# Decay sums of a state-space scan: running sums made once per layer with heads on partitions, and spread by products on three row groups

### What is the reference?

```python
def ssd_scan(x, dt, a, bm, cm, h0):          # q = 128 tokens of a chunk
    xdt = x * dt[..., None]
    da = dt * a
    def step(h, inp):
        xc, dac, bc, cc = inp
        cum = jnp.cumsum(dac, axis=1)
        seg = cum[:, :, None, :] - cum[:, None, :, :]
        decay = jnp.exp(jnp.where(causal, seg, -jnp.inf))
        cb = jnp.einsum('bthn,bshn->btsh', cc, bc) * decay
        y = jnp.einsum('btsh,bshp->bthp', cb, xc)
        y = y + jnp.einsum('bthn,bhpn->bthp', cc, h) * jnp.exp(cum)[..., None]
        last = cum[:, -1]
        w_s = jnp.exp(last[:, None, :] - cum)
        h = h * jnp.exp(last)[:, :, None, None] + jnp.einsum('bshn,bshp->bhpn', bc * w_s[..., None], xc)
        return h, y
    h, ys = lax.scan(step, h0, (chunks(xdt), chunks(da), chunks(bh), chunks(ch)))
```

### Which lines change?

The running sums of all chunks are made once in each layer, ahead of the first chunk: `DA` is now the stationary operand (four chunks of eight heads, 32 columns) and the triangle the moving one, so that the sums come out with chunk and head on 32 partitions and the tokens along the row. This is done three times, for partitions 0 to 31, 32 to 63 and 64 to 95 of bank 4, and ScalarE copies all 96 rows to SBUF (`CUM_ROWS`, in the place of the cosines, which are not in use there). In each chunk a product then picks one row and spreads it: the stationary operand is a column of the identity, broadcast, on 32 partitions, and the moving one is `CUM_ROWS`. Products for bank 2 read the first row group, those for bank 3 the second, those for bank 4 the third, and the three kinds alternate in the instruction stream. The number of products in a chunk stays sixteen.

```diff
--- before.py
+++ after.py
@@ -357,6 +357,7 @@
         at[0] = hid_at
         HIDL = view(NHID - 1, TOK, parts=True)
         cos, sin = (slice(CONSTS[n][0], CONSTS[n][0] + TOK) for n in ("cos", "sin"))
+        CUM_ROWS = CONST[0:3 * 32, cos.start:cos.start + 2 * P + NS]
         HIDH = [HIDH[:, b, :] for b in range(NHID - 1)] + [CONST_PARTS[:, cos]]
         HID = [HID[:, b, :] for b in range(NHID - 1)] + [CONST[:, sin]]
         HIDL = [HIDL[:, b, :] for b in range(NHID - 1)] + [CONST_PARTS[:, sin]]
@@ -413,7 +414,7 @@
         k_turned, k_copied, k_used, k_fresh, k_kept = (sem(n) for n in (
             "keys_turned", "keys_copied", "keys_used", "fresh_keys_scored", "key_scores_kept"))
         ssd = {n: sem("ssd_" + n) for n in ("da", "cum", "seg", "ws", "turned", "taken", "scores", "sums", "near_decay", "decay",
-                                            "weighed", "y", "h", "state", "masked", "first_group")}
+                                            "weighed", "y", "h", "state", "masked", "first_group", "row_sums", "rows")}
         att = {n: sem("att_" + n) for n in ("scores", "inverted", "masked", "exp", "normed", "turned", "copied", "out",
                                             "out_read")}
         rms = {n: sem("gated_norm_" + n) for n in ("squared", "summed", "std", "inverse", "spread", "scaled")}
@@ -1054,6 +1055,16 @@
                 pe.matmul(bank(1, 512, slice(0, NS))[:, 136:144], c("block_s", NS), DA[0:NS, NCHUNK, :], start=True, stop=True
                           ).then_inc(ssd["cum"], 1)
 
+                for n in range(3):
+                    r = slice(32 * n, 32 * n + 32)
+                    for half in range(2):
+                        pe.matmul(bank(4, 512, r)[:, half * P:(half + 1) * P],
+                                  DA[:, 4 * half:4 * half + 4, :].rearrange("p c h -> p (c h)"), c("tri"), start=True, stop=True)
+                    mm = pe.matmul(bank(4, 512, r)[:, 2 * P:2 * P + NS],
+                                   DA[0:NS, NCHUNK - 3:NCHUNK + 1, :].rearrange("p c h -> p (c h)"), c("tri_s", NS),
+                                   start=True, stop=True)
+                mm.then_inc(ssd["row_sums"], 1)
+
                 def open_chunk(ch):
 
                     first, L = CHUNKS[ch]
@@ -1064,7 +1075,6 @@
                     for t in range(4):
                         mm = pe.transpose(bank(0, rows=rows)[:, t * P:(t + 1) * P], XBC[:, t, cols], c("ident"))
                     mm.then_inc(ssd["turned"], 1)
-                    tri = c("tri_s", L)[:, 0:L] if last else c("tri")
                     mask = CAUSAL16_S[rows, 0:L] if last else CAUSAL16
                     if ch == 0:
                         pe.wait_ge(pool_step, 3)
@@ -1072,15 +1082,26 @@
                         by_head = bank(3 + half - 1, 512, rows).rearrange("p (j t) -> p j t", t=P)[:, :, 0:L]
                         pe.matmul(by_head, IDENT16[rows, 0:L], mask.unsqueeze(1).broadcast_to([L, 4, L]),
                                   start=True, stop=False, skip_group_check=True)
-                    for h in range(SSD_HEADS):
-                        pe.matmul(bank(2 + h // 4, 512, rows)[:, (h % 4) * P:(h % 4) * P + L],
-                                  DA[rows, ch, h:h + 1].broadcast_to([L, L]), tri, start=False, stop=True,
-                                  skip_group_check=True)
+                    if ch == 0:
+                        pe.wait_ge(ssd["rows"], 1)
+
+                    def picked(r, h):
+
+                        one = r.start + (3 if last else ch % 4) * SSD_HEADS + h
+                        return c("ident")[r, one:one + 1]
+
+                    near, far, both = (slice(32 * n, 32 * n + 32) for n in ((0, 0, 2) if last else (0, 1, 2)))
+                    of_chunk = slice(ch // 4 * P, ch // 4 * P + L)
                     for j in range(4):
-                        for h in (j, 4 + j):
-                            r = slice((h // 4) * 64, (h // 4) * 64 + 64)
-                            mm = pe.matmul(bank(4, 512, r)[:, j * P:j * P + L],
-                                           DA[rows, ch, h:h + 1].broadcast_to([L, 64]), tri, start=True, stop=True)
+                        at = slice(j * P, j * P + L)
+                        pe.matmul(bank(2, 512, rows)[:, at], picked(near, j).broadcast_to([32, L]), CUM_ROWS[near, of_chunk],
+                                  start=False, stop=True, skip_group_check=True)
+                        pe.matmul(bank(3, 512, rows)[:, at], picked(far, 4 + j).broadcast_to([32, L]), CUM_ROWS[far, of_chunk],
+                                  start=False, stop=True, skip_group_check=True)
+                        for g in range(2):
+                            mm = pe.matmul(bank(4, 512, slice(64 * g, 64 * g + 64))[:, at],
+                                           picked(both, 4 * g + j).broadcast_to([32, 64]), CUM_ROWS[both, of_chunk],
+                                           start=True, stop=True)
                     mm.then_inc(ssd["sums"], 1)
                     pe.wait_ge(ssd["state"] if ch else ssd["seg"], max(ch, 1))
                     pe.matmul(bank(1, 512, rows)[:, 256:256 + L], XBC[0:SSD_STATE, 4, cols], XBC[0:SSD_STATE, 5, cols],
@@ -1561,6 +1582,8 @@
                         act.wait_ge(k_fresh, FRESH_TICKS.index(k) + 1)
                         copy(FRESH[:, FRESH_TICKS.index(k), :], bank(7, NS)).then_inc(k_kept, 1)
 
+                act.wait_ge(ssd["row_sums"], 1)
+                copy(CUM_ROWS, bank(4, 2 * P + NS, slice(0, 96))).then_inc(ssd["rows"], 1)
                 act.wait_ge(ssd["seg"], 1)
                 act.activation(WS[:, 0:NCHUNK, :], WS[:, 0:NCHUNK, :], ACT.Exp)
                 act.activation(WS[0:NS, NCHUNK, :], WS[0:NS, NCHUNK, :], ACT.Exp).then_inc(ssd["ws"], 1)
```

### What does the profiler show before the change?

One profiled execution on the slowest core, in us unless ns is written; L12 is line 12 of the kernel. 1 busy time (PEld: TensorE's weight loads), 2 busy tenths in 40 slices (PEclk: granted clock), 3 DMA queues, 4 the chain that ended last, 5 costly groups with the idle time before them and its releaser, 6 DMA issues.

```text
span 3409.3 us, 49972 instructions
## 1 busy us (share of the span) xinstructions
PE 3192.8 (94%) x19418; PEld 2610.1 (77%) x19418; DVE 1874.7 (55%) x3014; ACT 1210.7 (36%) x2294; POOL 656.2 (19%) x663
## 2 busy tenths in 40 slices
PE   7899999888899999999999998997898999999997
PEld 4455467557899999999854554775598999999996
DVE  5579784425754533435454996744366543434346
ACT  4256714252521212212143666243334212212223
POOL 0000000031043433424200000001202433424330
PEclk9899999898999999999999999997899999999999
DMA  4101115344011111111121110341620111111111
GB/s 141 47 31 38 36 32 155 91 123 130 7 38 56 32 56 44 41 53 35 61 54 45 34 38 29 92 133 46 198 54 25 32 56 44 41 53 35 54 38 68
DMA packets 168248, 205.77 MB, mean 60 GB/s; under 512 B 61185, under 2 KB 136258, under 8 KB 166850
## 3 DMA queue, kind: packets, MB, share of 16 engines
q1 hardware_dynamic: 155330, 194.08, 19.0%
q10 hardware_dynamic: 12672, 8.39, 0.9%
HBM read 189.33 MB, written 13.08 MB: 59 GB/s over the span
## 4 chain that ended last, share of the span: by engine, by line
PE 74%; DVE 9%; issue 8%; ACT 4%; SPq 2%; DMA 2%; POOL 0%; ACTq 0%; DVEq 0%; POOLq 0%; PEldq 0%
PE PS L800 46%; PE PS L781 9%; PE PS L813 2%; PE PS L882 2%; SPq L455 2%; PE PS L914 2%; DVE MIX L1782 1%; ACT X L1409 1%; PE PS L840 1%; PE PS L1010 1%; PE PS L975 1%; DMA RING<-cache_k 1%; PE PS L1158 1%; PE PS L1076 1%; ACT WORK_parts L1407 1%
## 5 line engine op out<-in xcount | busy, mean ns | idle before, releaser
L800 PE MATMUL PS<-WORK_parts,WHIGH_parts 128*128 128x352 f32 x3936 | 807.4, 326 | 18.9 <-DVE MIX_parts L2312 10.5
L800 PEld LDWEIGHTS PS<-WORK_parts,WHIGH_parts 128*128 128x128 f32 x3936 | 669.8, 190 | 22.8 <-issue 22.8
L800 PE MATMUL PS<-WORK_parts,RING_parts 128*128 128x352 f32 x3024 | 656.0, 325 | 0.0
L781 PE MATMUL PS<-X,RING 128*128 128x512 f32 (+1 forms) x1824 | 591.1, 487 | 6.8 <-DVE WORK L1800 5.0
L781 PEld LDWEIGHTS PS<-X,RING 128*128 128x128 f32 x1824 | 299.5, 191 | 298.3 <-issue 296.2
L800 PEld LDWEIGHTS PS<-WORK_parts,RING_parts 128*128 128x128 f32 x3024 | 520.4, 189 | 0.0
L1782 DVE SCALAR_TENSOR_TENSOR WORK<-WORK,VEC 128x1072 f32<-128x1072 f32 (+1 forms) x236 | 466.6, 1977 | 8.4
L1358 ACT ACTIVATE WORK<-PS 128x32 f32<-128x32 f32 (+8 forms) x444 | 192.6, 491 | 761.0 <-PE PS L800 566.7
L519 POOL TENSOR_TENSOR RING_parts<-RING,WHIGH_parts 128x1024 fp32r<-128x1024 f32 (+2 forms) x184 | 373.1, 2028 | 428.0 <-ACT WHIGH_parts L1358 423.3
L800 PE MATMUL PS<-X_parts,WHIGH_parts 128*128 128x352 f32 x2016 | 436.7, 325 | 0.0
L1780 DVE TENSOR_SCALAR WORK<-WORK,VEC 128x1072 f32<-128x1072 f32 (+1 forms) x90 | 70.3, 781 | 517.1 <-ACT WORK L1358 517.1
(11 more groups left out here) (341 smaller groups left out, 3867.6 us busy)
## 6 DMA issues: line engine op xcount, KB each, us to landing
RING<-w_up SPq DMA_DIRECT2D x88, 512.0 KB, 3.6
RING<-cache_k SPq DMA_DIRECT2D x256, 128.0 KB, 2.2
RING<-cache_v SPq DMA_DIRECT2D x200, 128.0 KB, 2.8
RING<-w_in SPq DMA_DIRECT2D x46, 512.0 KB, 3.7
RING<-w_down SPq DMA_DIRECT2D x80, 256.0 KB, 2.7
RING<-cache_v ACTq DMA_DIRECT2D x56, 128.0 KB, 3.3
RING<-cache_kidx SPq DMA_DIRECT2D x192, 32.0 KB, 1.8
WORK<-w_out SPq DMA_DIRECT2D x12, 512.0 KB, 6.3
```

Of the source, the lines that this page charges most:

```text
L781: mm = pe.matmul(job_psum(n, w, first=first), stationary(k), moving(k)[:, first:first + w], start=k == 0, stop=k == k_tiles - 1)
L800: mm = pe.matmul(thirds(n)[:, third, :], a, x[:, third * THIRD:(third + 1) * THIRD], start=k == 0 and part == 0, stop=k == tiles - 1 and p ...
```

### How long did it take before?

| | |
|---|---|
| time, median of 3 | 3420.84 us (3422.05, 3420.84, 3408.66) |
| profiled execution, its span | 3409.3 us |
| TensorE busy | 3192.8 us, 94% |
| VectorE busy | 1874.7 us, 55% |
| ScalarE busy | 1210.7 us, 36% |
| GpSimd busy | 656.2 us, 19% |
| chain that ended last | TensorE 74%, VectorE 9%, issue 8%, ScalarE 4% |
| stage of layer 1, 505 to 640 us: TensorE busy | 120.52 us of 135.00, granted clock 0.98 |
| stage of layer 2, 2185 to 2315 us: TensorE busy | 117.54 us of 130.00, granted clock 0.99 |

### What was predicted before the run?

TensorE's chain of waits was taken to bound the state-space stage. Savings of 28 us (sixteen full chunks), about 1 us (first chunk) and perhaps 0.5 us (short last chunks), less 3 us, gave 26 us off: 3395 us, between 3385 and 3409 us.

### Did it help?

Slower: a run takes 1.1% more time than it did.

The change makes the kernel slower: 3453.76 us (median of 4, 3448.59 to 3458.47) against 3418.38 us before (one more execution than in the table above, 3415.91 us), ratio 1.0107, 95% interval [1.0088, 1.0126]. The profiled execution spans 3448.8 us, 39.5 us more than that of before.

A forecast was written before the change was run, and what follows sets the result against it.

The forecast's parts named there:

- what the sums lose, the stage loses: State-space stage: waits chain through TensorE, with ScalarE and VectorE behind it, so time lost by the 2.80 us decay sums shortens the stage.
- VectorE and the key pages: Each chunk: named as a smaller loss; VectorE idles only 0.76 us before its copy, key pages must come in a shorter chunk.
- three row groups run side by side: Decay sums of each full chunk: products on three row groups overlap, about 1.05 us for all, 1.75 us saved.
- The other side: Decay sums: row groups of 32 take turns, 2.8 us a chunk as before, 3424 us; no chance of its own given.
- The making of the sums: Each layer: nine new products and one copy cost an estimated 1.5 us, 3 us in all.
- ScalarE's copy of the rows costs nothing: Making of the sums in each layer: the copy passes behind the transposes and masks.
- The first chunk: First chunk of layer 1, whose sums were put at 2.89 us: about 1 us more saved.

### Why was the prediction wrong?

The forecast was 3395 us, 26 us less than before. The time rose to 3453.76 us, ratio 1.0107 [1.0088, 1.0126], which was given a chance of 0.04.

**Main cause.** The change alternates full-width and half-width picks over 32 rows. This keeps the third row group from running beside the others, so that a chunk's sums take 3.13 us instead of 2.80 us, and with it TensorE's granted clock drops to half (1.2 GHz) for 51.2 us of the fourteen full chunks behind the first of each layer; before, they had none. These fourteen chunks take 21.1 us more. Nearly all of that lies in chunks that contain time at half clock: the four without any take 15.5 us on average (the same four before: 15.4 us), the five with 3.4 us of it 17.3 us, and the five with 6.8 us of it 18.3 us (these ten before: 15.7 us). An estimate from these numbers comes near: half of 51.2 us for the clock is 25.6 us, the longer sums are 14 x 0.33 = 4.6 us, and TensorE's waits for key pages and their copies went from 18.9 to 13.5 us, which makes 24.8 us. With the same picks ordered by width and nothing else changed, the sums take 2.11 us, 17.1 us are at half clock, and the kernel's ratio falls from 1.0107 to 1.0019 [1.0002, 1.0035].

**That what the sums lose, the stage loses: right.** With three kinds of equal width (and the decays of heads 4 to 7 left out of one factor, so twelve products instead of sixteen) the sums went from 2.80 to 1.09 us and the chunk lost 1.77 us on average. VectorE and the key pages did not take it back. The kernel then took 3412.13 us, ratio 0.9970 [0.9951, 0.9989].

**That three row groups run side by side, 1.05 us a chunk: the step that failed.** Not because three row groups cannot: with equal widths they took 1.09 us. It failed because the prediction added up each row group by itself and did not ask whether products of two widths run together. Here they did not. In the trace after the change a round takes 0.78 us, 0.42 us for two full-width picks side by side and 0.36 us for the half-width pair, and the weight load idles 0.17 us before the width changes back. The price of one change is 0.17 us by two pairs of kernels, alternating and ordered by width: (3.13 - 2.11) / 6 with 32 rows and (3.85 - 2.81) / 6 with 96 rows. The timeline of before had the sign:

```profile
556.60 1.97 PEld L1076 LDWEIGHTS PS<-CONST,WORK 128*128 128x128 f32 x16
...
556.81 1.95 PE L1076 MATMUL PS<-CONST,WORK 128*128 128x128 f32 x16
...
558.68 0.85 PEld L1082 LDWEIGHTS PS<-CONST,WORK 128*64 128x64 f32 x16
558.69 1.09 PE L1082 MATMUL PS<-CONST,WORK 128*64 128x128 f32 x16
...
561.83 0.38 PEld L1022 LDWEIGHTS PS<-RING,WORK 128*32 128x32 f32 x16 [0.17 <-issue]
```

The first weight load of the full-width products (L1076) starts 0.2 us ahead of its product; that of the half-width ones (L1082), where the width changes, starts 0.01 us ahead, and that of the quarter-width ones (L1022) follows 0.17 us of idle time. The Trainium skill, "TensorEngine Tiling (Array Packing)", section "Key Properties", says that a change of tiling mode drains the array, though a change of tile does not. The traces agree as far as they show a pause at these changes of width, and they give its price, 0.17 us.

**The other side, that the row groups take turns and the chunk needs 2.8 us as before, 3424 us.** The size of the sums was near (3.13 us), the reason was another: the first two row groups do run together, and the changes of width take the time back. It also left out the clock, which makes most of the distance from 3424 us to 3454 us.

**The clock: not in the prediction at all.** It took the granted clock of the stage as given. In the windows of the fourteen chunks TensorE is busy 91% of the time before at a clock of 1.00 and 94% after at 0.89, so the busy share does not tell of it; a chunk of the change that ran wholly at the full clock was busy for 14.58 of 15.40 us, 95%. The Trainium skill, "TensorE: Matmul & The Clock Gate", section "What's actually happening", ties the two levels to how busy the array has been; by the profile's busy share this trace does not bear that out. What the runs show is which edits brought the clock back. At half clock in the fourteen chunks of one traced execution each were:

| | widths alternating | ordered by width | one width, three abreast |
|---|---|---|---|
| picks over 32 rows | 51.2 us | 17.1 us | 0 us |
| picks over 96 rows | 3.4 us | 0 us | |

All executions agree: the mean granted clock of the whole kernel was 0.951 to 0.957 in the four of the change, 0.962 to 0.968 in 25 of before, 0.957 to 0.962 in the ten with 32 rows by width, and 0.962 to 0.964 in the four with 96 rows alternating. So few rows at work and the alternation give the 51 us only together; neither alone does. But the clock is not all of the loss: with picks over 96 rows alternating it was back and the kernel still took 3450.85 us, ratio 1.0086 [1.0055, 1.0117], as the sums took 3.85 us a chunk. More full-array work ahead of the picks (the mask products twice or four times) left 44.4 and 37.5 us at half clock. The fourteen chunks grew by 6.7 and 18.4 us for 6.0 and 18.2 us of added work, while TensorE's waits for key pages and their copies grew from 13.5 to 16.8 and 19.2 us. How the chip weighs rows, pauses and neighbouring work stays open.

**The making of the sums, 1.5 us a layer: mis-sized.** It puts off the first chunk by 3.7 and 3.5 us, 7.2 us in all against 3 us in the sum. The three copies run one after the other, and almost wholly at half clock: the clock fell after TensorE had waited 2.0 us for VectorE at the stage's start, as it did before. That ScalarE's copy of the rows costs nothing was right: TensorE never waited for it. With the picks over 96 rows by width, where a chunk costs what it did, the kernel still measures 1.0017 [1.0001, 1.0032].

**The first chunk, about 1 us won in layer 1: wrong in sign.** It takes 3.2 and 3.5 us more, as 13.3 and 13.9 us of it are at half clock, before 3.4 us each. With the picks over 96 rows by width it takes as long as before (16.4 and 16.7 us, before 16.4 each), with 3.4 and 4.0 us at half clock, so the loss comes with the picks and not with the making alone. The 2.89 us that the prediction calls the sums of this chunk are the full-width ones alone; with the half-width ones (1.05 us) they are 3.94 us.

### What carries over to other kernels?

In these traces products on several row groups ran abreast only where they had one tile width: order a stream by width, or give all kinds the same. When small tiles have replaced full-array products, look at the granted clock of that stretch: small tiles with changes of width between them can cost more through the clock than their overlap wins, and then the loss shows in lines that the change did not touch. Work done once to save work in a loop has its own price, above all where the clock has just fallen: here 7.2 of the 39.5 us between the two traced executions.

### What did the hardware show that was not expected?

- A switch between full-width and half-width tiles costs 0.17 us at the full clock, with 32 rows as with 96.
- Three row groups of 32 rows, at equal width, run fully abreast: twelve f32 products of 128 columns in 1.09 us, where eight over the whole array took 1.78 us.
- TensorE can be busy 94% of a stretch by the profile and spend 51.2 of 239.8 us at half clock; code that did not change (turning a key page) then takes 1.90 us instead of 1.02 to 1.09 us.
- Time at half clock that was won back did not shorten the stage by itself: with the mask products done four times 13.7 us less were at half clock, and TensorE waited 5.7 us longer for key pages and their copies.
